# Two of four weight sums per pair made by adding DMA transfers in a fast matrix product

### Which function is being tuned?

```python
h = modulate(rms_norm(x, norm_g[layer, 1]), sh2, sc2)
x = x + g2[:, None, :] * (jnp.square(jax.nn.relu(h @ w_ff1[layer])) @ w_ff2[layer])
```

### What was edited?

Sums 0 and 2 of `w_sum` (odd plus even quarter of the right half, and right plus left of the even quarter) are no longer made by VectorE from the loaded panel. GpSimd issues for each a plain load of one quarter from `w_ff2` in HBM into the slot, waits for it, and issues a second transfer of another quarter with `accum_op=ALU.add` into the same slot. Sums 1 and 3 stay on VectorE and build on them or on the panel (sum 1 adds a quarter to slot 0, sum 3 adds one to slot 1). The issuing routine `load_sums` stands in GpSimd's queue between the loads of `ada_w` in layer 0, and after the norm in layer 1. The loads of the panels are unchanged.

```diff
+            def load_sums(layer, b):
+                for j in range(4):
+                    n = 4 * fast_ix(layer, b) + j
+                    def quarter(odd, m):
+                        return ff2_v[layer][:, KC * b + odd:KC * b + KC:2, 256 * j + 128 * m:256 * j + 128 * m + 128]
+                    if n:
+                        pool.wait_ge(lo_form, LO_FORM0 + 5 * (n - 1) + 2)
+                        pool.wait_ge(ws_add, WS_ADD0 + 2 * (n - 1) + 1)
+                    pool.dma_start(w_sum[:, 0, :, :], quarter(0, 1)).then_inc(s0_in, 16)
+                    if n:
+                        pool.wait_ge(lo_form, LO_FORM0 + 5 * (n - 1) + 5)
+                    pool.dma_start(w_sum[:, 2, :, :], quarter(0, 0)).then_inc(s2_in, 16)
+                    pool.wait_ge(s0_in, S0_IN0 + 32 * n + 16)
+                    pool.dma_start(w_sum[:, 0, :, :], quarter(1, 1), accum_op=ALU.add).then_inc(s0_in, 16)
+                    pool.wait_ge(s2_in, S2_IN0 + 32 * n + 16)
+                    pool.dma_start(w_sum[:, 2, :, :], quarter(0, 1), accum_op=ALU.add).then_inc(s2_in, 16)
             pool.wait_ge(norm[1]["h"], KC)
-            for c in range(34, 48):
+            for c in range(34, 42):
                 load_second(c)
+            load_sums(0, 1)
+            for c in range(42, 48):
+                load_second(c)
+            load_sums(0, 2)
...
             pool.wait_ge(norm[3]["h"], KC)
+            for b in FAST:
+                load_sums(1, b)
...
                 else:
-                    act.wait_ge(ws_add, WS_ADD0 + 4 * n + W_SUM[k] + 1)
+                    if k in (1, 4):
+                        act.wait_ge(s0_in if k == 1 else s2_in, (S0_IN0 if k == 1 else S2_IN0) + 32 * n + 32)
+                    else:
+                        act.wait_ge(ws_add, WS_ADD0 + 2 * n + (1 if k == 2 else 2))
...
-                if k == 0:
+                if k == 1:
                     dve.wait_ge(raw_in[p % 2], 16 * (p // 2 + 1))
...
+                    dve.wait_ge(s0_in, S0_IN0 + 32 * n + 32)
+                    if n:
+                        dve.wait_ge(lo_form, LO_FORM0 + 5 * (n - 1) + 3)
                     terms = w_sum[:, 0, :, :], w_quarter(raw, p, 0, 0)
...
                     if s == 7:
-                        for k in range(3):
-                            weight_sum(B, 1, k)
+                        weight_sum(B, 1, 1)
...
-                    for k in {4: (0, 1), 5: (2,), 6: (3,)}.get(s, ()):
+                    for k in {4: (1,), 6: (3,)}.get(s, ()):
                         weight_sum(B, 0, k)
...
                 for j in range(1, 3):
-                    for k in range(3):
-                        weight_sum(B, j + 1, k)
+                    weight_sum(B, j + 1, 1)
```

More of the change, by code:

```diff
@@ L237, in trunk_kernel @@
         vq_in = [sem("vq_in0"), sem("vq_in1"), sem("vq_in2")]
+        s0_in, s2_in, S0_IN0, S2_IN0 = vq_in[0], vq_in[1], 320, 256
         page_free, v_used = sem("page_free"), sem("v_used")
@@ L462, in load_ff @@
                             sp.wait_ge(lo_done, form_count(n - 2, 6))
-                            sp.wait_ge(ws_add, WS_ADD0 + 4 * (n - 2) + 4)
+                            sp.wait_ge(ws_add, WS_ADD0 + 2 * (n - 2) + 2)
                         sp.dma_start(raw[:, j % 2, :, :], ff2_v[layer][:, KC * b:KC * b + KC, 256 * j:256 * j + 256]).then_inc(raw_in[j % 2], 16)
@@ L1644, in weight_sum @@
                 p = t // 2
-                if k == 0:
+                if k == 1:
                     dve.wait_ge(raw_in[p % 2], 16 * (p // 2 + 1))
[L1647 to L1654, removed]
+                    dve.wait_ge(s0_in, S0_IN0 + 32 * n + 32)
+                    if n:
+                        dve.wait_ge(lo_form, LO_FORM0 + 5 * (n - 1) + 3)
                     terms = w_sum[:, 0, :, :], w_quarter(raw, p, 0, 0)
-                elif k == 2:
-                    terms = w_quarter(raw, p, 0, 0), w_quarter(raw, p, 0, 1)
-                else:
-                    dve.wait_ge(ws_add, WS_ADD0 + 4 * n + 2)
+                else:
+                    if n:
+                        dve.wait_ge(lo_done, form_count(n - 1, 5))
+                    dve.wait_ge(ws_add, WS_ADD0 + 2 * n + 1)
                     terms = w_sum[:, 1, :, :], w_quarter(raw, p, 1, 0)
```

### What does the profiler show before the change?

The page is one execution under the profiler, slowest core; times in us unless marked ns, Lnnn a source line. Parts: engine busy times, 40 slices in busy tenths (PEclk is TensorE's granted clock), DMA queues, the critical chain, the costliest instruction groups (busy, mean ns, idle before and its releaser), DMA issues.

```text
span 1336.9 us, 26135 instructions
## 1 busy us (share of the span) xinstructions
PE 1308.7 (98%) x10430; PEld 1220.3 (91%) x10430; DVE 785.6 (59%) x1511; ACT 534.8 (40%) x968; POOL 193.3 (14%) x270
## 2 busy tenths in 40 slices
PE   8999999999999999999999999999999999999997
PEld 6789877788898998998999999999999999999997
DVE  3534432676554646956954653667556488697465
ACT  3433431555333524534533331324344354454354
POOL 4200063881310200000000210002101000000000
PEclk9999999999999999999999999999999999999999
DMA  9977788214664446354252332213223313314232
GB/s 334 380 235 256 244 267 276 96 64 168 212 221 158 158 158 197 119 189 158 95 172 66 95 95 64 68 64 95 95 64 111 95 63 100 120 65 127 88 133 99
DMA packets 128833, 195.97 MB, mean 147 GB/s; under 512 B 5884, under 2 KB 104713, under 8 KB 125652
## 3 DMA queue, kind: packets, MB, share of 16 engines
q1 hardware_dynamic: 112004, 122.83, 28.4%
q0 software_dynamic: 16720, 71.64, 15.2%
HBM read 189.82 MB, written 4.62 MB: 145 GB/s over the span
## 4 chain that ended last, share of the span: by engine, by line
PE 89%; DVE 4%; DMA 2%; issue 2%; ACT 1%; POOL 1%; SPq 0%; POOLq 0%; DVEq 0%; ACTq 0%
PE gemm L2012 62%; PE gemm L2470 11%; PE gemm L2441 3%; PE aux_ps L2047 2%; PE gemm L2168 2%; DMA raw_panels<-in_w_in_ab 1%; PE stat_ps L2180 1%; PE aux_ps L2216 1%; PE stat_ps L2358 1%; ACT P L1021 1%; PE stat_ps L2116 1%; DVE w_lo L1637 1%; DMA ada_w<-in_w_ada 1%; PE aux_ps L2097 1%; DMA v_third<-in_cache_v 1%
## 5 line engine op out<-in xcount | busy, mean ns | idle before, releaser
L2012 PE MATMUL gemm<-h_split,w_hi 128*128 128x272 f32 (+1 forms) x3328 | 569.7, 293 | 3.8 <-DVE w_lo L1194 1.8
L2012 PEld LDWEIGHTS gemm<-h_split,w_hi 128*128 128x128 f32 x3328 | 470.7, 189 | 42.9 <-issue 37.0
L2012 PE MATMUL gemm<-h_split,w_lo 128*128 128x272 f32 (+1 forms) x1664 | 346.4, 289 | 0.0
L2012 PEld LDWEIGHTS gemm<-h_split,w_lo 128*128 128x128 f32 x1664 | 263.0, 188 | 0.0
L1194 DVE TENSOR_TENSOR w_lo<-raw_panels,w_hi 128x1024 fp32r<-128x1024 f32 x160 | 195.0, 1222 | 110.2 <-ACT w_hi L692 109.0
L692 ACT ACTIVATE w_hi<-raw_panels 128x1024 fp32r<-128x1024 f32 x160 | 167.6, 1052 | 177.4 <-PE gemm L2012 145.7
L2012 PE MATMUL gemm<-hid_split,w_hi 128*128 128x272 f32 x1024 | 170.6, 288 | 0.0
L2012 PEld LDWEIGHTS gemm<-hid_split,w_hi 128*128 128x128 f32 x1024 | 144.7, 188 | 0.0
L2012 PE MATMUL gemm<-hid_split,w_lo 128*128 128x272 f32 x512 | 105.8, 288 | 0.0
L2470 PE MATMUL gemm<-hid_t,w_hi 128*128 128x272 f32 x512 | 97.9, 288 | 0.5 <-DVE c_sum L1736 0.4
L2470 PEld LDWEIGHTS gemm<-hid_t,w_hi 128*128 128x128 f32 x512 | 80.1, 188 | 1.2 <-issue 1.2
(11 more groups left out here) (356 smaller groups left out, 1837.7 us busy)
## 6 DMA issues: line engine op xcount, KB each, us to landing
raw_panels<-in_w_ff SPq DMA_DIRECT2D x68, 1024.0 KB, 5.4
ada_w<-in_w_ada POOLq DMA_DIRECT2D x36, 1024.0 KB, 5.4
kv_ring<-in_cache_k SPq DMA_DIRECT2D x64, 256.0 KB, 3.5
raw_panels<-in_w_in_ab SPq DMA_DIRECT2D x12, 1024.0 KB, 12.2
kv_ring<-in_cache_v POOLq DMA_DIRECT2D x36, 256.0 KB, 4.4
raw_panels<-in_w_in_c SPq DMA_DIRECT2D x8, 1024.0 KB, 5.5
v_third<-in_cache_v POOLq DMA_DIRECT2D x28, 256.0 KB, 5.3
ada_first<-in_w_ada POOLq DMA_DIRECT2D x8, 512.0 KB, 12.3
```

The lines of the kernel that those rows point to most:

```text
L2012: ins = mm(G[slot][:, 512 - T0W * (1 - half):512 + (T0W + rows) * half], w[:, s, k, :], rhs(k, part, T0W * half, T0W + rows * half), start ...
```

### How long did it take before?

| what | value |
| --- | --- |
| median of 3 runs | 1336.23 us |
| the profiled execution, its span | 1336.9 us |
| PE busy | 1308.7 us, 98% |
| DVE busy | 785.6 us, 59% |
| ACT busy | 534.8 us, 40% |
| POOL busy | 193.3 us, 14% |
| granted clock of PE | 9 (in tenths, the highest digit) in all 40 slices |
| software DMA queue | 16720 packets, 71.64 MB, 15.2% of 16 engines |

### What was predicted before the run?

The prediction took TensorE, busy for 98% of the span, to bound the kernel. Its terms, 14 + 14 + 12 + 5 = 45 us of loss on 1336 us, gave 1381 us, between 1356 and 1408.

### Faster or slower?

Slower: a run takes 6.8% more time than it did.

The changed kernel takes 1426.18 us (median of 4, 1422.98 to 1433.23) beside 1335.98 us for the kernel before (the median of 4, one run more than above): a ratio of 1.0679, 95% interval 1.0658 to 1.07, so 90 us slower. The prediction had 1381 us and a range that ended at 1408. The profiled execution is the slowest of the four, 1433.23 us; all that follows on where the time went is read from it.

The account below looks back on a forecast made before the run.

Parts of the forecast that it names:

- the direction: Whole kernel: slower by over 0.2%, chance 0.93; within 0.2%, 0.05; faster by over 0.2%, 0.02.
- VectorE's relief: On VectorE: 32 additions of 0.69 us each go, freeing an engine for which TensorE hardly waits; no gain counted.
- the first stop: Layer 0, before unit 7 of the up projection: request queued behind chunk 41's load, so TensorE stands for 14 us.
- the stop in the first pair of each block: Pair 0 of every block: pair 1's sum, added only after the fifth form, lands late; about 3.5 us, four times, 14 us.
- The adding transfer: DMA into a slot of `w_sum`: an adding transfer of 256 KB estimated at 4.5 us.
- the stop in the second pair: Pair 1 of each block: the same order delays the sum of PSUM banks by some 3 us, four times, 12 us.
- layer 0 running late: Both blocks of layer 0: they run late anyway, 5 us more.

### Why was the prediction wrong?

**The main cause.** The kernel is slower because the DMA-made sums arrive late and three engines work in order: VectorE and ScalarE stand at the missing sum, so PSUM is not evicted and TensorE stops, 12 times and for 70.3 us. After the stops it runs part of its matmuls at half the clock, 24.6 us more busy time for the same 10430 matmuls. Together that is the 94.4 us between the two profiled spans (1336.9 and 1431.3 us). It is shown for layer 1 by giving the sums of every second pair slots of their own, so that requests leave a pair earlier: both fast down projections of that layer fell from 59.2 and 61.8 us to 42.0, where the kernel before took 42.2, with the same transfers and at full clock. In layer 0 no run took all stops away; there the cause rests on the timeline and on the two edits below that shortened them.

**Right: the direction, and that VectorE's relief is worth nothing.** The prediction counted no gain from the 32 additions that go. VectorE's busy time fell by 17 us, and in layer 1 with its own slots, where no sum held TensorE up, a block gained at most 0.2 us.

**Right: the first stop.** It was put at 14 us, from a request queued behind a 1 MB load that cannot leave before 532 us. It measured 14.6 us, and its parts were near too: the sum was expected at about 543 us and VectorE's addition that needs it began at 543.91. With only this request moved ahead of those loads the stop vanished and the kernel took 1407.99 us, 18 us less.

**Wrong in size: the stop in the first pair of each block, 3.5 us predicted, 5.8 to 8.1 measured (26.2 us for four in place of 14).** The mechanism was as said: the add for the next pair leaves only after the fifth form of this one (the fifth weight operand that VectorE has split), and the eviction of unit 7 stands behind it. The term that was mis-sized is the time from that form to the sum: allowed were 5.8 us, and it was 8.1 to 8.9 (at the longest, the form ended at 1148.92 and VectorE's sum began at 1157.77). The adding transfer was put at 4.5 us, from plain loads of 1 MB and 512 KB that took 5.4 and 4.9. In these four places VectorE's sum began 6.4 to 7.8 us after the issue of the add began, and the issue of slot 2's load, 0.77 us, goes ahead of it. Over the whole kernel, adding transfers into slot 0 landed in 5.7 us (median), up to 8.2; plain loads of the same 256 KB took 3.4 into slot 0 and 4.7 into slot 2. In three of the four places the longer time is the whole excess; in the second block of layer 0 (8.1 us) 2.3 us more come on top. The lines of the issues into slot 0 in the changed kernel, each with its time to landing from the start of the issue (load, then add):

```profile
L670 POOL DMA_DIRECT2D w_sum<-in_w_ff x16: 762/776/781, 532.9 to 1291.0; - x16
...
DMA to landing us min/median/max: 3.3/3.4/5.8
```

```profile
L675 POOL DMA_DIRECT2D w_sum<-in_w_ff x16: 1307/1339/1349, 539.0 to 1294.7; - x16
...
DMA to landing us min/median/max: 4.4/5.7/8.2
```

The Trainium skill, "DMA: Bandwidth & Descriptors", section on the anatomy of one DMA on the SWDGE path, gives a fit of about 2.0 us plus the bytes over 436 GB/s, for 256 KB an estimate of 2.6 us. This trace does not agree: 3.4 us for the load and 5.7 for the add, and the measurement decides.

**Wrong in size: the stop in the second pair, 3 us predicted, 5.6 to 6.3 measured (23.8 us in place of 12).** It is the same term again: a load issued at 1166.60 us, when the second form had freed the slot, was followed by its add only at 1172.47, behind the wait for slot 2's form, and by VectorE's sum at 1180.77, where VectorE's own additions took 0.69 us each. The prediction had the sum of PSUM banks (VectorE) delayed; the last link measured was ScalarE's copy of a bank that this sum needs, which stood behind the same missing weight sum. With the add of slot 0 put ahead of the wait for slot 2, the stops of the first pairs fell to 5.3 us and those of the second to about 14, and the kernel took 1393.47 us; so the order in GpSimd's queue carried most of the one. What is left of the other is the two transfers in series from the moment the slot is free; second slots, which let them start a pair earlier, took it away in layer 1. By the Trainium skill's page "DMA: Bandwidth & Descriptors", section "SWDGE vs HWDGE vs iDMA", an accumulating transfer can be issued by GpSimd alone, which would keep it from moving to another engine's queue; all 32 adds of this trace are in GpSimd's queue, and no run here tried another.

**Wrong: the clock was left out.** The prediction counted a stop as its own length and had no term for what TensorE's clock does after it, without giving a reason; this is the largest single miss, 24.6 us. The granted clock fell with the stops and came back after matmuls had run again. Windows of the changed kernel, TensorE only (stretch, length, busy time and matmuls, granted clock, DMA share, GB/s); the last two lie within the third:

```profile
1150.80:1153.90 3.10, 3.10 (x26) 1.00 0.90 224
1153.90:1160.40 6.50, 0.02 (x1) 0.73 0.92 172
1160.40:1167.40 7.00, 6.98 (x44) 0.76 0.00 0
1167.40:1174.20 6.80, 6.80 (x57) 1.00 0.33 69
...
1161.40:1162.40 1.00, 1.00 (x7) 0.50 0.00 0
1165.40:1166.40 1.00, 1.00 (x11) 1.00 0.00 0
```

After a stop of 6.5 us TensorE ran 44 matmuls in 7.0 us, and in the next 6.8 us, at full clock, 57. The mean of 0.76 is a mix of the two levels, 1.2 and 2.4 GHz: 0.50 and 7 matmuls in one of these microseconds, 1.00 and 11 in a later one. Over the whole kernel this is 24.6 us, a third on top of the idle time. When the stops of layer 1 went, the clock in its two fast down projections stood at 1.00 again, where it had been 0.88 and 0.86.

**The account.** Predicted were 14 (first stop) + 14 (first pairs) + 12 (second pairs) + 5 (layer 0 running late) = 45 us; measured in the profile are 14.6 + 26.2 + 23.8 of stops in the first three places, 5.7 in three short stops at the end of the third or the start of the last pair, and 24.6 of slow matmuls. That 5 and 5.7 are alike is chance: the short stops stood in no term of the sum (before one of them ScalarE had waited 5.33 us for the sum in slot 2), and of the lateness in layer 0 only the 2.3 us in its second block were found. Of the 50 us that were missed, half is the length of the stops and half the clock. With the three remedies together (the first request early, slot 0's add ahead of the wait for slot 2 in layer 0, second slots in layer 1) the kernel took 1367.28 us; what stays are 20 us of stops in layer 0, where the slots are still single, and slower matmuls after them. Why some adds take twice as long to land as others is open in part. The slow landings go with a load issued just ahead: with slot 0's add issued before slot 2's load it landed in 4.7 us (4.3 to 5.6) in place of 5.7 (4.4 to 8.2). What holds the second transfer up, no run isolated.

### What carries over to other kernels?

Where TensorE is full, a helper engine's work is free only as long as nothing that replaces it arrives later: compare the new latency, request to landing with every wait ahead of it in the issuing queue, with the time that the slot leaves. Two transfers in series into a single slot called for a second slot here, so that the request could leave a stage earlier. And count a stop of TensorE at more than its length: here each 10 us of stops cost 3.5 us more of matmul time at the lower clock.

### What was not expected of the hardware?

An adding transfer of 256 KB into SBUF landed in 5.7 us (4.4 to 8.2) against 3.4 (3.3 to 5.8) for a plain load into the same slot. Its issue on GpSimd is recorded with 1.34 us where the plain one has 0.77, but it does not hold the queue that long: an add issued at 539.03 us was followed by the next at 539.82. After a stop of 6.5 us the granted clock was 0.50 for part of what followed, 7 matmuls in a microsecond in place of 11.
